# A hybrid decoder block with a PEER expert layer: the order of selections and dots, and the slots of the last value quads

## What was changed

One selection now stands ahead of dot 0; selection w follows dot 7w - 5 (dots 2, 9, 16, ... 100). The quads up to 57 alternate between the two sets of slots as before; quads 58 to 63 go round three sets, the third being the four slots in `ada_ring` that the u rows used. The first quad of the third set waits for all dots. The weights of the last unit are transposed on TensorE behind quad 58 instead of 59, and the second half of the output is built in `w_ring` instead of `ada_ring`.

```diff
@@ -53,6 +53,7 @@
 GATHERS = HEADS * TOPK
 QUADS = GATHERS // 4
 EARLY = 5 * TOPK
+TAIL_QUAD = 58
 
 
 COLS = {}
@@ -110,6 +111,16 @@
 def row_place(i):
 
     return i % 4 * 4 + i // 4
+
+
+def quad_set(k):
+
+    return k % 2 if k < TAIL_QUAD else (k - TAIL_QUAD) % 3
+
+
+def quad_turn(k):
+
+    return sum(quad_set(m) == quad_set(k) for m in range(k + 1))
 
 
 def quad_after(k):
@@ -149,6 +160,7 @@
 UNITS = 6
 FIRST_UNIT_CHUNK = 2
 EARLY_EXP = (5, 8, 11, 14)
+SELECT_DOTS = {7 * w - 5: w for w in range(1, HEADS)}
 UP_EXP = {1: 4, 5: 5, 9: 6, 13: 7, 18: 8, 22: 9, 27: 10, 31: 11}
 UP_GELU = {3: 0, 11: 1, 20: 2, 28: 3}
 HOT_DOTS = tuple(106 + 3 * b for b in range(GB))
@@ -200,7 +212,7 @@
         acc_first = silu_row[:, :]
         gain = first[:, D:2 * D]
         x2_second = first[:, 0:D]
-        fin_second = ada_ring[:, 0, :]
+        fin_second = w_ring[:, 0, :]
         h_raw = mixer[:, 7696:7696 + KC * (TOK + 1)].rearrange("p (k t) -> p k t", k=KC)
 
         def halves_of(ap):
@@ -210,7 +222,7 @@
         arena = mixer[:, 0:DENSE * TOK].rearrange("p (b t) -> p b t", b=DENSE)
         u_rows = [ada_ring[:, i, :] for i in range(4)] + halves_of(mixedT[:, :, :])
         v_rows = [keys_sb[:, :], mixer[:, DENSE * TOK:DENSE * TOK + D], w_ring[:, 2, :], w_ring[:, 3, :]] \
-            + halves_of(hT[:, :, :]) + halves_of(mixedT[:, :, :])
+            + halves_of(hT[:, :, :]) + halves_of(mixedT[:, :, :]) + u_rows[0:4]
         d_rows = [w_ring[:, i // 2, i % 2 * DHALF:(i % 2 + 1) * DHALF] for i in range(DSLOTS)]
         EXTRA = DENSE * TOK + D
         value_w = [mixer[:, EXTRA + i * 512:EXTRA + (i + 1) * 512] for i in range(2)]
@@ -370,7 +382,7 @@
         s_bests, s_bexp, s_uidx = sem("s_bests"), sem("s_bexp"), sem("s_uidx")
         s_fold, s_ifold, s_ips, s_vidx = sem("s_fold"), sem("s_ifold"), sem("s_ips"), sem("s_vidx")
         s_u = [sem(f"s_u{i}") for i in range(EARLY_USLOTS)]
-        s_v = [sem(f"s_v{i}") for i in range(VSLOTS)]
+        s_v = [sem(f"s_v{i}") for i in range(3 * 4)]
         s_d = [sem(f"s_d{i}") for i in range(DSLOTS)]
         s_u_used, s_v_quad, s_acc, s_d_used = sem("s_u_used"), sem("s_v_quad"), sem("s_acc"), sem("s_d_used")
         s_dots, s_gelu, s_wfold, s_wps, s_valw = sem("s_dots"), sem("s_gelu"), sem("s_wfold"), sem("s_wps"), sem("s_valw")
@@ -555,10 +567,13 @@
                 if k == 1:
                     pool.wait_ge(s_second, 4)
                     pool.wait_ge(s_u_used, EARLY)
-                if k >= 2:
-                    quads_done(pool, k - 2)
+                earlier = [m for m in range(k) if quad_set(m) == quad_set(k)]
+                if quad_set(k) == 2 and not earlier:
+                    pool.wait_ge(s_u_used, GATHERS)
+                elif earlier:
+                    quads_done(pool, earlier[-1])
                 for g_ in range(4):
-                    slot, at_ = k % 2 * 4 + g_, w * TOPK + 4 * g_ + b
+                    slot, at_ = quad_set(k) * 4 + g_, w * TOPK + 4 * g_ + b
                     g.indirect_dma_start(v_rows[slot], None, peer_v,
                                          bass.IndirectOffsetOnAxis(ap=v_idx[:, at_:at_ + 1], axis=0),
                                          bounds_check=NKEY * NKEY - 1, oob_is_err=False).then_inc(s_v[slot], 16)
@@ -892,7 +907,7 @@
                 w, b = divmod(k, 4)
                 pe.wait_ge(s_valw, w + 1)
                 for g_ in range(4):
-                    pe.wait_ge(s_v[k % 2 * 4 + g_], 16 * (k // 2 + 1))
+                    pe.wait_ge(s_v[quad_set(k) * 4 + g_], 16 * quad_turn(k))
                 for q in range(4):
                     if k == QUADS // 2:
                         pe.wait_ge(s_accfirst, q + 1)
@@ -900,7 +915,7 @@
                         at_ = g_ * P + b * 24
                         last = mm(bank[ACC_BANKS[q]][g_ * GROUP:(g_ + 1) * GROUP, :],
                                   value_w[w % 2][:, at_:at_ + GROUP],
-                                  v_rows[k % 2 * 4 + g_][:, q * 512:(q + 1) * 512],
+                                  v_rows[quad_set(k) * 4 + g_][:, q * 512:(q + 1) * 512],
                                   start=(w % PH == 0 and b == 0), stop=(w % PH == PH - 1 and b == 3))
                     if k % (QUADS // 2) == QUADS // 2 - 1:
                         last.then_inc(s_acc, 1)
@@ -937,7 +952,7 @@
                     row_weight((k + 3) // 4)
                 if k in (50, 54):
                     row_weight((k + 2) // 4)
-                if k == 59:
+                if k == TAIL_QUAD:
                     row_weight(HEADS - 1)
                 if (k + 7) % 4 == 0 and (k + 7) // 4 < HEADS:
                     row_index((k + 7) // 4)
@@ -1669,16 +1684,12 @@
             v.tensor_reduce(own8[:, :], ident[:, :].rearrange("p (j k) -> p j k", j=8), AX, ALU.add
                             ).then_inc(s_fold, 1)
             select(0)
-            select(1)
             dve.wait_ge(s_fold, 3)
             dve.wait_ge(s_zero, 2)
             for n in range(GATHERS):
-                u, i = divmod(n, TOPK)
-                if i == 0 and 2 * u + 2 < HEADS:
-                    select(2 * u + 2)
                 dot(n)
-                if i == 7 and 2 * u + 3 < HEADS:
-                    select(2 * u + 3)
+                if n in SELECT_DOTS:
+                    select(SELECT_DOTS[n])
                 if n in NORM_DOTS:
                     gate_norm(NORM_DOTS[n])
                 if n in WEIGHTS_OUT:
```

## The computation

```python
def peer_ffn(t, w_q, sub_keys, u_tab, v_tab):
    q = (tf @ w_q).reshape(T, PEER_HEADS, 2, PEER_HALF)
    s = einsum('thpd,hpnd->thpn', q, sub_keys)
    sv, si = top_k(s, 16)                       # per half
    cand_s = sv[:, :, 0, :, None] + sv[:, :, 1, None, :]
    cand_i = si[:, :, 0, :, None] * 128 + si[:, :, 1, None, :]
    top_s, pos = top_k(cand_s, 16)
    idx = take_along_axis(cand_i, pos)
    g = softmax(top_s)
    # in chunks of 128 tokens
    act = gelu(einsum('cd,chkd->chk', xc, u_tab[idx]))
    return einsum('chk,chkd->cd', g * act, v_tab[idx])
```

## Baseline

| | |
|---|---|
| median of three runs | 1732.41 us |
| profiled execution, its own time | 1737.76 us |
| its span | 1735.9 us |
| PE busy | 1344.2 us (77%) |
| DVE busy | 1194.4 us (69%) |
| POOL busy | 888.1 us (51%) |
| DMA, mean rate | 365 GB/s |
| chain that ended last: DMA, DVE, POOL | 32%, 30%, 16% |

### One profiled run, no edit

The page is one execution under the profiler, slowest core; times in us unless marked ns, Lnnn a source line. Parts: engine busy times, 40 slices in busy tenths (PEclk is TensorE's granted clock), DMA queues, the critical chain, the costliest instruction groups (busy, mean ns, idle before and its releaser), DMA issues.

```text
span 1735.9 us, 18786 instructions
## 1 busy us (share of the span) xinstructions
PE 1344.2 (77%) x6900; PEld 940.3 (54%) x6900; DVE 1194.4 (69%) x2071; ACT 191.3 (11%) x401; POOL 888.1 (51%) x603
## 2 busy tenths in 40 slices
PE   5878997999999999974245666777767586778775
PEld 4447786887888888851013333344444353445432
DVE  7869898876599999986678787754434354444342
ACT  2013664002111111110000000000000000000000
POOL 3401232332145555554768888875654555546642
PEclk8998998999999999986667677688988888889987
DMA  9997887898688999988999999999999999999996
GB/s 374 414 420 307 332 322 294 361 422 341 228 307 332 369 374 365 392 342 328 388 365 346 373 395 386 363 395 403 395 411 400 391 389 402 389 392 399 401 349 255
DMA packets 117300, 633.90 MB, mean 365 GB/s; under 512 B 30154, under 2 KB 30410, under 8 KB 49866
## 3 DMA queue, kind: packets, MB, share of 16 engines
q0 software_dynamic: 73728, 397.69, 58.0%
q1 hardware_dynamic: 43488, 235.09, 34.4%
HBM read 769.84 MB, written 2.10 MB: 445 GB/s over the span
## 4 chain that ended last, share of the span: by engine, by line
DMA 32%; DVE 30%; POOL 16%; issue 13%; PE 8%; ACT 1%; POOLq 0%; SPq 0%; DVEq 0%; ACTq 0%
DMA ada_ring<-in_peer_u,lru_sq 21%; DVE ada_ring L1597 9%; DMA ada_ring<-in_w_ada 6%; PE ps L599 6%; DVE ada_ring L1231 5%; POOL ada_ring L543 5%; POOL hT L562 3%; DVE mixedT L1597 3%; DMA mixedT<-in_peer_v,sqsum 3%; POOL w_ring L562 2%; POOL mixedT L562 2%; PE ps L901 1%; POOL keys_sb L562 1%; POOL mixer L562 1%; DVE picks L1536 1%
## 5 line engine op out<-in xcount | busy, mean ns | idle before, releaser
L543 POOL DMA_INDIRECT ada_ring<-in_peer_u,lru_sq x230 | 400.3, 1741 | 373.0 <-DVE picks L1597 287.3
L1597 DVE CUSTOM_DVE_ANT_0 ada_ring<-ada_ring,first 128x2048 f32<-128x2048 f32 x128 | 290.2, 2291 | 312.9 <-DMA ada_ring<-in_peer_u,lru_sq 312.8
L901 PE MATMUL ps<-keys_sb,mixer 128*32 128x512 f32 x256 | 164.6, 804 | 166.5 <-DMA w_ring<-in_peer_v,sqsum 166.5
L901 PE MATMUL ps<-hT,mixer 128*32 128x512 f32 x512 | 166.5, 810 | 153.2 <-DMA mixedT<-in_peer_v,sqsum 153.2
L1597 DVE CUSTOM_DVE_ANT_0 ada_ring<-ada_ring,silu_row 128x2048 f32<-128x2048 f32 x102 | 230.4, 2290 | 52.9 <-DMA ada_ring<-in_peer_u,lru_sq 52.5
L1231 DVE CUSTOM_DVE_ANT_0 ada_ring<-ada_ring,silu_row 128x2048 f32<-128x2048 f32 x96 | 224.9, 2352 | 34.6 <-DMA ada_ring<-in_w_ada 33.8
L870 PE MATMUL ps<-mixer,w_ring 128*128 128x256 f32 x1024 | 232.8, 386 | 7.5 <-DVE x2T L1637 7.5
L870 PEld LDWEIGHTS ps<-mixer,w_ring 128*128 128x128 f32 x1024 | 194.3, 192 | 53.1 <-issue 17.9
L806 PE MATMUL ps<-hT,w_ring 128*128 128x256 f32 x1024 | 221.9, 379 | 0.7 <-ACT first L1119 0.7
L599 PE MATMUL ps<-hT,w_ring 128*128 128x256 f32 x960 | 215.5, 385 | 2.8 <-DMA w_ring<-in_w_chunks 2.0
L806 PEld LDWEIGHTS ps<-hT,w_ring 128*128 128x128 f32 x1024 | 194.2, 190 | 27.2 <-ACT first L1119 0.9
(11 more groups left out here) (257 smaller groups left out, 1558.0 us busy)
## 6 DMA issues: line engine op xcount, KB each, us to landing
ada_ring<-in_w_ada SPq DMA_DIRECT2D x96, 1024.0 KB, 10.0
w_ring<-in_dense SPq DMA_DIRECT2D x128, 512.0 KB, 7.9
w_ring<-in_w_chunks SPq DMA_DIRECT2D x48, 1024.0 KB, 8.7
w_ring<-in_w_qkv SPq DMA_DIRECT2D x16, 640.0 KB, 11.6
ada_ring<-in_peer_u,lru_sq POOLq DMA_INDIRECT x230, 12.9
x2T<-in_xT SPq DMA_DIRECT2D x1, 2048.0 KB, 8.4
first<-in_gates SPq DMA_DIRECT2D x1, 1024.0 KB, 13.6
keys_sb<-in_keys SPq DMA_DIRECT2D x1, 1024.0 KB, 18.0
```

What stands on the lines that cost most here:

```text
L543: g.indirect_dma_start(u_rows[early_slot(n)], None, peer_u, bass.IndirectOffsetOnAxis(ap=u_idx[:, n:n + 1], axis=0), bounds_check=NKEY * N ...
L901: last = mm(bank[ACC_BANKS[q]][g_ * GROUP:(g_ + 1) * GROUP, :], value_w[w % 2][:, at_:at_ + GROUP], v_rows[k % 2 * 4 + g_][:, q * 512:(q + ...
L1597: v.tensor_tensor_reduce(u_rows[slot], u_rows[slot], h_token[t], 1.0, 0.0, ALU.mult, ALU.add, dots[t][:, m:m + 1]).then_inc(s_u_used, 1)
```

## Timing with the edit

About level: a run takes 0.47% less time than it did.

The changed kernel takes 1727.03 us (median of 16 runs, 1719.18 to 1731.77), the kernel before 1735.23 us in the 16 runs beside it (1728.53 to 1737.04). The ratio is 0.9953, 95% interval 0.9939 to 0.9967: about 8 us less. The profiled execution of the changed kernel took 1722.05 us, 5 us under its median, and that of the kernel before 1737.76 us, 2.5 us over. So the two spans, 1720.2 and 1735.9 us, are further apart than the kernels are.

A forecast was written before the change was run, and what follows sets the result against it. The prediction took VectorE to set the pace at the start of the dots and the gathers at the end. Gains of 8 us at the end and 2 at the start sum to 10 us, giving 1722.5 us, range 1715 to 1729.

The forecast's parts named there:

- The tail: Last value quads: a third set lifts the DMA share from 0.82 to 0.98, so 50 us becomes 41.8, 8 us less.
- all of the gain lies on the path to the last quad: End of the kernel: the whole 8 us saved on gathers lies on the path to the end.
- The last weights, one quad earlier,: End of the kernel: the last weights come one quad earlier, named beside the third set, with no size of their own.
- The early dots: Start of the dots: dots fill VectorE's 13.41 us wait, but it stops again until 465 us; gain 1 to 3 us.
- 24 dots and five selections: Start of the dots on VectorE: this much work done at about 556 us, against 558 before.
- The dense up products: TensorE works on them until 761 us and the second value quad waits behind, partly holding back the 1 to 3 us.
- The strongest way to no gain: Gate norms behind dots 1 and 6 delay the dots some 8 us, the DMA-bound middle carries it through: 1732 us.
- The sum: Whole kernel: 8 us from the end plus 2 from the early dots, 10 us less, so 1722.5 us.
- some 10 us had been estimated: Start of the dots: the first gathered row should land at 454 us or so, estimated from waits in the trace.

## Review

### Why the prediction held, and where its steps did not

The main cause is the third set of slots for the last value quads. With the tail changed alone the kernel took 1729.24 us, 0.9965 (0.9951 to 0.9978) of the kernel before; from the start of the last dot to the end its trace has 53.6 us against 60.0. With two sets GpSimd spent 23.4 us of that stretch waiting for TensorE to multiply the quad two back; with the third, 5.1 us, for the quad three back. Gathers of several quads then overlap. By the middles this is the larger part of the 8 us; the interval, some 4 to 8.5 us, overlaps that of the order of selections and dots.

**The tail was to give 8 us.** It had been sized by moving the same data at a DMA share of 0.98 instead of 0.82. In the traces the tail is 6.3 to 7.6 us shorter, and alone it was worth about 6 us in time, with 8 inside the interval. The mechanism held, and the share passed the forecast: 1.02 at 419 to 421 GB/s from 1680 to 1700 us. Before that GpSimd waits 5.16 us for the last dot ahead of the first quad of the third set, which takes the slots of the dots' rows.

That all of the gain lies on the path to the last quad missed. In the profile before, the rows that TensorE waits for last are those of the last quad, which it starts on 49.1 us after the start of the last dot; the end comes 10.9 us later. In the changed kernel they are those of the last but one: it starts on them after 35.5 us, 13.6 us sooner, but then has two quads and transposes to do, and the end comes 16.9 us later. Work of TensorE that the transfers had hidden takes 6.0 us back, so 7.6 us are left. That this lies so near the forecast of 8 is in part luck.

The Trainium skill (DMA: Bandwidth & Descriptors, "Where 436 GB/s comes from") says that for transfers between HBM and SBUF the HBM side binds at about 358 GB/s, which is half of a stack's bandwidth, one core's share of two. The traces differ: this program on one core moved 395 GB/s from 1100 to 1640 us before the change, and 419 to 421 GB/s in the changed tail, so the measurement decides.

**The last weights, one quad earlier,** were named as part of the tail's help, with no time of their own. With that line alone the kernel took 1734.06 us, ratio 0.9999 (0.9983 to 1.0015). They gave nothing that can be measured.

**The early dots were to give 1 to 3 us,** because VectorE would fill one wait and meet another: behind dot 1 stands a gate norm that needs ScalarE's exponential of head 0. That is what the trace shows: two dots at 449 and 452.5 us, then 10.06 us of idling, then dot 2 with no wait of its own. The forecast had counted 24 dots and five selections done 2 us sooner; from the last instruction of selection 0 on, they came 0.3 us sooner (113.9 us instead of 114.2). The Trainium skill (PSUM — Partial Sum Buffer, "Engine vs sequencer instructions") says that VectorE's queue is strict first in, first out; the trace agrees, as the dot behind the waiting norm did not start ahead of it. At dot 79 VectorE was 0.6 us ahead of the kernel before, counted likewise. With the norms moved back, the first by three dots and the others by six, it was 7.0 us ahead, and the time in six runs fell to 1720.82 us, ratio 0.9922 (0.9902 to 0.9942) against 0.9953 (0.9939 to 0.9967): by the middles, the wait had cost some 5 us, with intervals that just touch.

**The dense up products were to hold back even the small gain.** In the changed kernel they did not: GpSimd issued the second value quad 0.30 us after its previous gather, as it had before the change. There the transposes that the quad waits for had ended 3.7 us ahead of the issue (764.97 and 768.65 us), so a gain of 1 to 3 us had room. They bind only once the dots are really earlier: with the norms moved, the same issue waited 8.01 us for TensorE. This step missed in the changed kernel and was right one step further on.

**What stays open.** The new order of selections and dots, alone, took 1730.6 us, ratio 0.9975 (0.996 to 0.999): some 4 us, where the traces show VectorE only 0.2 us ahead at dot 79. The interval reaches from 7 us down to the 2 us that were forecast. Moving selections 1 to 12 alone (ratio 0.999, 0.9975 to 1.0005) or 13 to 15 alone (0.9985, 0.9968 to 1.0002) gave no gain clear of noise. Where those microseconds arise was not found: between the profiles the stretch ahead of the dots varied by 5.5 us and that from dot 79 to the last dot by 11 us, by no visible rule.

**The strongest way to no gain** was that the norms behind dots 1 and 6 set the dots back. The wait behind dot 1 came (10.06 us), but it was paid out of the time that the early start had won; behind dot 6 there was none.

**The sum** was 10 us; 8 us were measured. Alone, the tail and the order were worth some 6 and 4 us, which agrees with both figures within the intervals. The forecast of 1722.5 us lies 4.5 us below the median, and 2.8 of these are the kernel before, whose median was 1735.23 us in the runs beside the changed kernel and 1732.41 us in the three before it.

### What to carry to other kernels

When the last transfers of a ring wait for the buffer two back, look for memory that is free by then, and give the end of the ring a third set. The DMA share of that stretch against the one before it gives a first size of the gain; from it goes the work that then stands behind the last rows, here 6 us of TensorE that the waiting had hidden. When work is pulled forward into a wait, read what else stands in the engine's program order beside it; here one small norm behind the second dot took back what the early start had won. Put its wait where its result is sure to be there.

### What was not expected of the hardware

The first gathered row was used 5.5 us after its issue (443.50 to 448.99 us), with a DMA share of 0.17 from 430 to 444 us; some 10 us had been estimated. And one and the same program varied by 12.6 us between runs (1719.18 to 1731.77).
